# Two chunks of a GDN Neumann inversion on 128 partitions, in place of one on 64

**Profiler page.** The page is one execution under the profiler, slowest core; times in us unless marked ns, Lnnn a source line. Parts: engine busy times, 40 slices in busy tenths (PEclk is TensorE's granted clock), DMA queues, the critical chain, the costliest instruction groups (busy, mean ns, idle before and its releaser), DMA issues.

```text
span 16298.7 us, 213112 instructions; the slowest of 8 cores (16222.2 to 16298.7 us)
## 1 busy us (share of the span) xinstructions
PE 13470.2 (83%) x67567; PEld 6685.2 (41%) x67959; DVE 5327.0 (33%) x7126; ACT 6209.0 (38%) x12721; POOL 1344.0 (8%) x1753
## 2 busy tenths in 40 slices
PE   4779995998776997877899999744898769996799
PEld 2333332443333443333577777532444223332344
DVE  4831112111253111666322222476212671110211
ACT  3458883111354111555311111233312337886310
POOL 0001112000042000000000000133000001111200
PEclk9978886878867987788555555555999888887999
DMA  5210007214247224111100000233615220002614
GB/s 156 64 36 18 19 17 208 56 55 160 74 104 189 58 80 135 44 46 43 29 13 12 10 12 9 46 66 72 175 49 174 70 59 20 19 18 59 194 49 149
DMA packets 991243, 1167.80 MB, mean 72 GB/s; under 512 B 335024, under 2 KB 729408, under 8 KB 985536
## 3 DMA queue, kind: packets, MB, share of 16 engines
q1 hardware_dynamic: 910384, 1044.93, 21.1%
q0 software_dynamic: 79776, 109.21, 4.4%
HBM read 746.18 MB, written 516.90 MB: 77 GB/s over the span
## 4 chain that ended last, share of the span: by engine, by line
PE 71%; DMA 8%; issue 8%; ACT 6%; DVE 5%; POOL 1%; SPq 0%; ACTq 0%; DVEq 0%; POOLq 0%
PE psum L341 69%; ACT arena L353 5%; DVE arena L359 3%; PE psum L344 2%; DVE arena L378 1%; DMA arena<-fox_w_in 1%; DMA YT<-arena 1%; POOL arena L359 1%; ACT L353 1%; DVE arena L371 1%; DMA arena<-w_gate_up 1%; DMA arena<-fox_w_out 1%; DMA arena<-VS 1%; DMA arena<-OM 1%; DMA arena<-gdn_w_in 0%
## 5 line engine op out<-in xcount | busy, mean ns | idle before, releaser
L341 PE MATMUL psum<-arena 128*128 128x512 bf16 (+11 forms) x62056 | 13153.2, 374 | 2111.3 <-ACT arena L353 665.1
L341 PEld LDWEIGHTS psum<-arena 128*128 128x128 bf16 (+5 forms) x62448 | 6232.7, 138 | 8670.0 <-issue 6259.2
L353 ACT ACTIVATE arena<-psum 128x512 bf16<-128x512 f32 (+9 forms) x9546 | 4535.3, 523 | 7274.9 <-PE psum L341 5365.9
L359 DVE TENSOR_TENSOR arena<-arena,psum 128x512 bf16<-128x512 f32 (+4 forms) x1590 | 1179.1, 750 | 4589.4 <-PE psum L341 3845.2
L353 ACT ACTIVATE arena<-arena 128x1024 bf16<-128x1024 f32 (+8 forms) x1597 | 1013.7, 659 | 1523.8 <-DVE arena L359 979.9
L378 DVE RECIPROCAL arena<-arena 128x512 f32<-128x512 f32 (+3 forms) x894 | 1384.3, 1563 | 378.4 <-ACT arena L353 377.3
L359 POOL TENSOR_TENSOR arena<-arena 128x128 bf16<-128x128 bf16 (+3 forms) x1518 | 1200.3, 805 | 3501.7 <-ACT arena L353 2655.3
L344 PE MATMUL psum<-arena 128*128 128x128 bf16 (+3 forms) x5511 | 780.9, 248 | 710.2 <-POOL arena L359 299.2
L375 DVE COPY arena<-psum 65x512 f32<-65x512 f32 (+4 forms) x579 | 370.6, 640 | 2950.3 <-PE psum L341 2915.8
L359 DVE TENSOR_TENSOR arena<-arena 64x512 f32<-64x512 bf16 (+7 forms) x1139 | 888.3, 806 | 914.1 <-PE psum L341 556.6
L359 DVE TENSOR_TENSOR arena<-psum,arena 128x1024 bf16<-128x1024 bf16 (+6 forms) x1293 | 927.2, 735 | 617.2 <-PE psum L344 227.5
(11 more groups left out here) (19 smaller groups left out, 265.8 us busy)
## 6 DMA issues: line engine op xcount, KB each, us to landing
H<-arena SPq DMA_DIRECT2D x264, 512.0 KB, 5.0
arena<-H SPq DMA_DIRECT2D x264, 512.0 KB, 7.9
ACTT<-arena SPq DMA_DIRECT2D x704, 128.0 KB, 1.7
arena<-ACTT SPq DMA_DIRECT2D x32, 2816.0 KB, 11.6
YT<-arena SPq DMA_DIRECT2D x264, 256.0 KB, 4.6
arena<-YT SPq DMA_DIRECT2D x64, 1024.0 KB, 5.7
arena<-w_gate_up POOLq DMA_DIRECT2D x32, 1408.0 KB, 15.4
GS<-arena SPq DMA_DIRECT2D x132, 256.0 KB, 2.1
```

The lines of the kernel that those rows point to most:

```text
L341: self.P.add("tensor", lambda e: e.matmul(out, lhsT=lhsT, rhs=rhs, start=start, stop=stop), reads, writes, cost=c)
L353: self.P.add("scalar", lambda e: e.activation(out=out, in_=in_, func=func, scale=scale, **kw), reads, writes, cost=c)
L359: self.P.add(eng, lambda e: e.tensor_tensor(out=out, in0=in0, in1=in1, op=op), reads, writes, cost=self._vc(eng, out))
```

**Timings so far.**

- time, median of 2 runs: 16319.99 us (16227.93 to 16412.04)
- profiled execution, its own time: 16300.31 us
- its span, the slowest core: 16298.7 us (all cores: 16222.2 to 16298.7)
- TensorE matmul, weight load: busy share of the span: 83%, 41%
- VectorE, ScalarE, GpSimd: busy share: 33%, 38%, 8%
- chain that ended last, TensorE's share: 71%
- first and last store to XAD: 8013.2 and 10393.5 us from the start

**Reference program.**

```python
def gdn_chunk(state, inputs):
    q, k, v, g, beta = inputs
    ...
    lower = jnp.einsum('bhtd,bhsd->bhts', kb, kh) * jnp.exp(jnp.where(strict, diff, -jnp.inf))
    t_mat = jnp.eye(C, dtype=jnp.float32) + lower
    rhs = jnp.concatenate([vb, kb * jnp.exp(b)[..., None]], axis=-1)
    sol = lax.linalg.triangular_solve(t_mat, rhs, left_side=True, lower=True, unit_diagonal=True)
    u, w = sol[..., :GDN_DV], sol[..., GDN_DV:]
    v_new = u - jnp.einsum('bhcd,bhdv->bhcv', w, state)
    attn = jnp.einsum('bhtd,bhsd->bhts', qh, kh) * jnp.exp(jnp.where(incl, diff, -jnp.inf))
    ...
```

**Modification.** The work of one chunk is split in two. `front` does all that comes before the rounds, always in PSUM banks 4 to 7, and stores the q-k products by itself. `neumann` does the rounds for a pair of chunks: four float32 matmuls with shifting matrices put P0 of the two chunks one above the other on 128 partitions (and likewise Pt0), and P and Pt are kept in two forms each, stacked (128 x 64 a head) and block diagonal (128 x 128 a head). The block-diagonal form is the stationary operand and the stacked form the moving one, so one matmul serves one head of both chunks. The block-diagonal copies are written by two VectorE copies of 64 partitions each, and the stacked copies by ScalarE. One pair is in its rounds at a time, while the fronts of the next pair are interleaved with it.

```diff
--- before.py
+++ after.py
@@ -1257,17 +1257,31 @@
         I64b = I64.unsqueeze(1).to_broadcast([64, 8, 64])
         gsets = [{"kg": m.tile(128, [8, 256], BF16, "kg", dma=True), "qg": m.tile(128, [8, 256], BF16, "qg", dma=True),
                   "tok": m.tile(64, [4, 32], F32, "tok", dma=True)} for _ in range(3)]
-        csets = [{n: m.tile(64, [8, 64], F32, n) for n in ("GL", "GU", "P0", "Pt0", "P1", "Pt1", "Xt")} for _ in range(2)]
-        for C_ in csets:
+        fsets = [{n: m.tile(64, [8, 64], F32, n) for n in ("GL", "GU", "P0", "Pt0")} for _ in range(4)]
+        for C_ in fsets:
             C_["Bd"] = m.tile(16, [8, 64], F32, "Bd")
             C_["NBd"] = m.tile(16, [8, 64], F32, "NBd")
+        aots = [m.tile(64, [8, 64], BF16, "aot", dma=True) for _ in range(4)]
         E8 = sel.ap[:, 0:8, 0:64]
         ones16 = m.tile(16, [64], F32, "ones16")
         m.memset(ones16.ap, 1.0, [ones16])
         negm8 = m.tile(64, [2, 8, 64], F32, "negm8")
         for a_ in range(2):
             m.cp(negm8.ap[:, a_, :, :], negm.ap[:, a_, :].unsqueeze(1).to_broadcast([64, 8, 64]), [negm], [negm8])
-        xas = [m.tile(64, [2, 8, 64], BF16, "xa", dma=True) for _ in range(2)]
+        SHA = identf[0:64, 0:128]
+        SHB = m.tile(64, [128], F32, "SHB")
+        m.memset(SHB.ap, 0.0, [SHB])
+        m.cp(SHB.ap[:, 64:128], I64, [m.cf, SHB], [SHB])
+        SI = m.tile(128, [64], F32, "SI")
+        m.cp(SI.ap[0:64, :], I64, [m.cf], [SI])
+        m.cp(SI.ap[64:128, :], identf[64:128, 64:128], [m.cf, SI], [SI])
+        SIb = SI.ap.unsqueeze(1).to_broadcast([128, 8, 64])
+        NS = {n: m.tile(128, [8, 64], F32, n) for n in ("STP0", "STP1", "STPt0", "STPt1", "Xt")}
+        for n in ("BDP0", "BDP1", "BDPt0", "BDPt1"):
+            NS[n] = m.tile(128, [8, 128], F32, n)
+            m.memset(NS[n].ap, 0.0, [NS[n]])
+        xts = [m.tile(128, [8, 64], BF16, "xt", dma=True) for _ in range(2)]
+        XADf = m.XAD.rearrange("c s f -> (c s) f")
 
         def loads_a(gi):
             t0, nt = G2[gi]
@@ -1278,13 +1292,15 @@
             m.ld(g["qg"], g["qg"].ap[:, :, 0:GW], m.QG[:, :, tok0:tok0 + GW].rearrange("h d t -> d h t"))
             m.ld(g["tok"], g["tok"].ap[:, 0:2 * nt, :], TOKf[tok0:tok0 + GW, :].rearrange("(c s) f -> s c f", s=64))
 
-        def chunk_a(c):
+        def front(c):
             gi, cc = c // 4, c % 4
+            if cc == 0 and gi + 1 < len(G2):
+                loads_a(gi + 1)
             g = gsets[gi % 3]
             kg, qg, tok = g["kg"], g["qg"], g["tok"]
-            C = csets[c % 2]
-            xa = xas[c % 2]
-            bb = 4 * (c % 2)
+            C = fsets[c % 4]
+            aot = aots[c % 4]
+            bb = 4
             tsl = slice(c * 64, (c + 1) * 64)
             csl = slice(cc * 64, (cc + 1) * 64)
 
@@ -1311,46 +1327,81 @@
             yield
             m.tt(C["P0"].ap, bk3(2), C["GL"].ap, ALU.mult, [m.pb[bb + 2], C["GL"]], [C["P0"]])
             m.tt(C["P0"].ap, C["P0"].ap, tok.ap[:, cc, 24:32].unsqueeze(2).to_broadcast([64, 8, 64]), ALU.mult, [C["P0"], tok], [C["P0"]])
-            m.tt(xa.ap[:, 1, :, :], bk3(3), C["GU"].ap, ALU.mult, [m.pb[bb + 3], C["GU"]], [xa])
+            m.tt(aot.ap, bk3(3), C["GU"].ap, ALU.mult, [m.pb[bb + 3], C["GU"]], [aot])
+            m.st(XADf[c * 64:(c + 1) * 64, 512:1024], aot, aot.ap.rearrange("p h s -> p (h s)"))
             for h in range(8):
                 m.tr(bk3(0)[:, h, :], C["P0"].ap[:, h, :], I64, [C["P0"], m.cf], [m.pb[bb]])
             m.act(C["Pt0"].ap, bk3(0), AF.Copy, [m.pb[bb]], [C["Pt0"]])
             yield
-            m.tt(C["Xt"].ap, C["Pt0"].ap, I64b, ALU.add, [C["Pt0"], m.cf], [C["Xt"]])
-            Pp, Ptp = C["P0"], C["Pt0"]
+
+        def neumann(p):
+            F0, F1 = fsets[(2 * p) % 4], fsets[(2 * p + 1) % 4]
+
+            def b3(i):
+                return m.bank(i).rearrange("p (h s) -> p h s", h=8)
+
+            def flat(tl):
+                return tl.ap.rearrange("p h s -> p (h s)")
+
+            def evac_bd(bd, bk):
+                m.cp(bd.ap[0:64, :, 0:64], b3(bk)[0:64], [m.pb[bk]], [bd])
+                m.cp(bd.ap[64:128, :, 64:128], b3(bk)[64:128], [m.pb[bk]], [bd])
+
+            for (bk, key) in ((0, "P0"), (1, "Pt0")):
+                m.mm(m.bank(bk), lhsT=SHA, rhs=flat(F0[key]), start=True, stop=False, reads=[m.cf, F0[key]], writes=[m.pb[bk]])
+                m.mm(m.bank(bk), lhsT=SHB.ap, rhs=flat(F1[key]), start=False, stop=True, reads=[SHB, F1[key]], writes=[m.pb[bk]])
+            m.act(NS["STP0"].ap, b3(0), AF.Copy, [m.pb[0]], [NS["STP0"]])
+            evac_bd(NS["BDP0"], 0)
+            m.act(NS["STPt0"].ap, b3(1), AF.Copy, [m.pb[1]], [NS["STPt0"]])
+            evac_bd(NS["BDPt0"], 1)
+            Xt = NS["Xt"]
+            m.tt(Xt.ap, NS["STPt0"].ap, SIb, ALU.add, [NS["STPt0"], SI], [Xt])
+            yield
+            cur = 0
             for it in range(1, 6):
-                Pn, Ptn = (C["P1"], C["Pt1"]) if it % 2 == 1 else (C["P0"], C["Pt0"])
+                nx = 1 - cur
+                Pst, Pbd = NS["STP%d" % cur], NS["BDP%d" % cur]
+                Ptst, Ptbd = NS["STPt%d" % cur], NS["BDPt%d" % cur]
+                Pnst, Pnbd = NS["STP%d" % nx], NS["BDP%d" % nx]
+                Ptnst, Ptnbd = NS["STPt%d" % nx], NS["BDPt%d" % nx]
                 for h in range(8):
-                    m.mm(bk3(1)[:, h, :], lhsT=Ptp.ap[:, h, :], rhs=Pp.ap[:, h, :], start=True, stop=True, reads=[Ptp, Pp], writes=[m.pb[bb + 1]])
+                    m.mm(b3(2)[:, h, :], lhsT=Ptbd.ap[:, h, :], rhs=Pst.ap[:, h, :], start=True, stop=True, reads=[Ptbd, Pst], writes=[m.pb[2]])
                 if it < 5:
                     for h in range(8):
-                        m.mm(bk3(2)[:, h, :], lhsT=Pp.ap[:, h, :], rhs=Ptp.ap[:, h, :], start=True, stop=True, reads=[Ptp, Pp], writes=[m.pb[bb + 2]])
-                m.act(Pn.ap, bk3(1), AF.Copy, [m.pb[bb + 1]], [Pn])
+                        m.mm(b3(3)[:, h, :], lhsT=Pbd.ap[:, h, :], rhs=Ptst.ap[:, h, :], start=True, stop=True, reads=[Pbd, Ptst], writes=[m.pb[3]])
+                evac_bd(Pnbd, 2)
                 if it < 5:
-                    m.cp(Ptn.ap, bk3(2), [m.pb[bb + 2]], [Ptn])
+                    m.act(Pnst.ap, b3(2), AF.Copy, [m.pb[2]], [Pnst])
+                    m.act(Ptnst.ap, b3(3), AF.Copy, [m.pb[3]], [Ptnst])
+                    evac_bd(Ptnbd, 3)
                 yield
                 for h in range(8):
-                    m.mm(bk3(3)[:, h, :], lhsT=Pn.ap[:, h, :], rhs=C["Xt"].ap[:, h, :], start=True, stop=True, reads=[Pn, C["Xt"]], writes=[m.pb[bb + 3]])
-                m.tt(C["Xt"].ap, C["Xt"].ap, bk3(3), ALU.add, [C["Xt"], m.pb[bb + 3]], [C["Xt"]])
-                Pp, Ptp = Pn, Ptn
+                    m.mm(b3(0)[:, h, :], lhsT=Pnbd.ap[:, h, :], rhs=Xt.ap[:, h, :], start=True, stop=True, reads=[Pnbd, Xt], writes=[m.pb[0]])
+                m.tt(Xt.ap, Xt.ap, b3(0), ALU.add, [Xt, m.pb[0]], [Xt])
+                cur = nx
                 yield
-            m.act(xa.ap[:, 0, :, :], C["Xt"].ap, AF.Copy, [C["Xt"]], [xa])
-            m.st(m.XAD[c], xa, xa.ap.rearrange("p a h s -> p (a h s)"))
+            xt = xts[p % 2]
+            m.act(xt.ap, Xt.ap, AF.Copy, [Xt], [xt])
+            m.st(XADf[p * 128:(p + 1) * 128, 0:512], xt, xt.ap.rearrange("p h s -> p (h s)"))
+
+        def fronts(p):
+            for c in (2 * p, 2 * p + 1):
+                for _ in front(c):
+                    yield
 
         loads_a(0)
-        active = []
-        nxt = 0
-        while nxt < 66 or active:
-            while len(active) < 2 and nxt < 66:
-                if nxt % 4 == 0 and nxt // 4 + 1 < len(G2):
-                    loads_a(nxt // 4 + 1)
-                active.append(chunk_a(nxt))
-                nxt += 1
-            for gen in list(active):
-                try:
-                    next(gen)
-                except StopIteration:
-                    active.remove(gen)
+        for _ in fronts(0):
+            pass
+        for p in range(33):
+            gens = [neumann(p)]
+            if p + 1 < 33:
+                gens.append(fronts(p + 1))
+            while gens:
+                for gen in list(gens):
+                    try:
+                        next(gen)
+                    except StopIteration:
+                        gens.remove(gen)
         m.barrier()
         m.release(mk)
         if m.stop == (2, "m2a"):
```

**Predicted.** TensorE was taken to bound the stage; 33 pairs at 60 to 63 us instead of about 75 save about 400 to 500 us, waits and uncovered ends give back 100 to 150, so 320 us saved: 15980 us, range 15250 to 16350.

**After the run.** Slower: a run takes 4.6% more time than it did.

The change made the kernel slower: 16979.77 us in the median (16829.46 to 17378.71, 11 runs) against 16297.32 us before (10 runs); the ratio of the times is 1.0464, with a 95% interval of 1.036 to 1.0568. The prediction was 15980 us, faster.

A forecast was written before the change was run, and what follows sets the result against it.

The forecast's parts named there:

- What bounds the stage: In the changed stage: TensorE bounds it, with matmuls busy 2278.59 of 2295 us at a granted clock of 0.50.
- The count: Small float32 matmuls of the rounds: halved from 448 to 224 a pair of chunks.
- The price of one of them: One of the 224 rounds' matmuls with 128-column weights: 0.12 to 0.135 us, 27 to 30 us a pair.
- Stacking: Putting two chunks one above the other: 8 added large matmul instructions, 7 us a pair.
- Waits and uncovered ends: One pair in its rounds: waits for VectorE's copies and uncovered first fronts and last rounds give back 100 to 150 us.
- VectorE's load: In the changed stage: VectorE goes up to some 26 us a pair, still below TensorE.
- The clock: In this stage: fuller array use may raise the granted clock, giving 15100 to 15500 us; chance one in five.
- The way named for the other side: Rival: unhidden weight loads make each of the 224 cost 0.22 us, a pair 83 us, kernel 16600 us; 0.09 for slower.
- the front's large matmuls: Work before the rounds: 24 large float32 matmuls a pair at about 0.89 us, 21 us, counted before the change.
- the first place: The rounds' matmuls: from 49 us a pair before to 27 to 30 us, a change of -19 to -22 us.

**Why the prediction was wrong.**

**Main cause.** The change halves the count of the float32 matmuls in the rounds (448 to 224 a pair of chunks) but doubles the price of each, because their weights are 128 columns wide instead of 64. A float32 weight load of 128 columns takes about 0.22 us at clock 0.50 (527.3 us for 2399 of them), twice the 0.110 us that a matmul of 64 columns took before, so the load sets the pace. Using only 64 of the weight columns, with everything else left in place, brought one instruction from 0.236 to 0.112 us and the stage from 3101 to 2024 us; using only 64 of the rows left it at 0.232 us and 3029 us. With 64 weight columns the granted clock rose too, to 0.64, but a burst at clock 0.50 cost 0.114 us each, and these matmuls bring 908 of the 1077 us. With twice the moving columns for each load of 128 columns, an instruction still paced at 0.21 us. Then the stacking matmuls and the waits, which should have been paid from the gain, were pure loss: the stage took 3101 us in place of 2476.

**What bounds the stage: right.** The prediction said that TensorE does, at half clock. It was busy for 2451 of 2476 us before and for 2894 of 3107 us after.

**The count: right.** 2399 instructions in 1000 us, at 94.0 us a pair, are 225 a pair; 224 were forecast.

**The price of one of them: the step that failed.** The prediction put 0.12 to 0.135 us, 27 to 30 us a pair. It is 0.22 to 0.236 us, 53.1 us a pair. It was scaled up from bfloat16 products, which take 0.079 us with 64 weight and 64 moving columns; that says nothing of how a float32 load grows with its width. One row pointed to the other side, the 0.23 us from start to end of a float32 load of 128 columns, for a transpose in FoX at half clock; the prediction took part of that as hidden behind the matmul before. By itself that row couldn't settle the price, since the time of one load from start to end isn't the pace of many. In the stage before, a float32 load of 64 columns took 0.23 us too, and yet 0.110 us was the price of an instruction; a load of 128 columns for a matmul, in the stacking of the changed kernel, took 0.33 us:

```profile
9542.01 0.23 PEld L341 LDWEIGHTS psum<-arena 64*64 64x64 f32 x1 [0.63 <-issue]
```

```profile
9521.36 0.33 PEld L341 LDWEIGHTS psum<-arena 64*128 64x128 f32 x1 [0.52 <-issue]
```

The 64 columns more cost 0.10 us, nearly what they add to the price. Where such loads followed one another in the rounds, one took 0.216 us. The section "LDWEIGHTS (loading the stationary operand)" of the Trainium skill's page "TensorE: Matmul & The Clock Gate" gives a load as its columns divided by 1.2, in ns, whatever the rows. That only columns count agrees with these runs (0.232 us with 64 rows, 0.236 with 128). The size doesn't: an estimate by that rule is 107 ns for 128 columns, and the float32 loads here took 216 to 220 ns at half clock, so the measurement decides.

**Stacking: nearly right.** 7 us a pair were forecast, 8.2 us measured, 270 us over 33 pairs.

**Waits and uncovered ends: right in kind.** The forecast was 100 to 150 us. TensorE's idle time in the stage grew from 25 to 213 us, by 188 us, mostly waits for VectorE's copies. VectorE's load was well estimated: 273 us busy in 1000 us are 25.7 us a pair, forecast 26.

**The clock.** One chance in five was given to a higher clock in this stage. It stayed at 0.50 after the change. It did rise, to between 0.60 and 0.64, in the three experiments whose loads were narrower or fewer.

**The way named for the other side: right in its price.** The prediction's rival was 0.22 us an instruction and 16600 us, with chances of 0.09. The price was met; the time came out 380 us higher. Most of that is the pair, for which the rival counted 83 us where 94.0 were measured (11 x 33 = 363 us). Its reason was only half right: it supposed loads that no longer hide behind matmuls, but it is the matmuls that hide behind longer loads.

**Sum.** Against before, a pair takes 18.9 us more. By the rows of the profile the rounds' matmuls bring about 3.5 us of it, stacking 8.2, idle time 5.7 and the front's large matmuls 1.7. The prediction had -19 to -22 us in the first place. That one term, 23 to 26 us a pair over 33 pairs, accounts for about 800 of the 1000 us between forecast and result; stacking, the front's matmuls and idle time, each somewhat above its forecast, bring most of the rest.

**The idea of packing was sound, the block diagonal was not.** With the same pairs, the same stacking and the same schedule, but two 64 x 64 matmuls on the two halves of the stacked tiles, the stage took 2087 us and the kernel 0.978 of its time before the change (0.966 to 0.990). Part of that goes with the granted clock, which rose to 0.60. In a burst at clock 0.50, 64 such matmuls took 3.71 us; over 1000 us one cost 0.074 us. The Trainium skill's page "TensorEngine Tiling (Array Packing)" states under "Key Properties" that different tiles of the array can load weights and multiply in parallel; 0.058 us an instruction in the burst, where 0.110 was the price of one alone, agrees.

**What to carry to other kernels.**

Before small float32 matmuls are merged into a block diagonal, price the weight load at its new width: here, with 64 moving columns, the load of 128 columns set the pace, and half as many loads of twice the width gained nothing. Two independent 64 x 64 products on the two halves of the partitions need no zeros and no block-diagonal copies, and ran side by side here. In reading a trace, don't scale a price from another type, and don't take one load's time from start to end as its pace: compare the same kind of instruction at the two widths, or measure a burst of the new one.

**What was not expected of the hardware.**

- A float32 weight load of 128 columns took 0.216 to 0.220 us at clock 0.50, and the matmul of 64 columns was hidden behind it. Loads of 64 columns added nothing to the price: 0.110 us an instruction with 64 rows, 0.114 us in a burst with 128, where an eighth of a matmul of 512 columns is 0.885 / 8 = 0.11 us.
- Float32 matmuls of 64 x 64 on the upper and lower half of the partitions overlapped almost fully in a burst: 64 in 3.71 us at clock 0.50. Over 1000 us one cost 0.074 us, at a mean clock of 0.60.
- In the stage before the change TensorE was busy for 99% of the time at a granted clock of 0.50, the lower of its two levels. With two halves in use it was busy for 96% of 1000 us and averaged 0.60; with 128 rows and 64 weight columns it was busy for only 85% and averaged 0.64. Why was not tried.
